# Projection matmuls beside a gated scan: two k-blocks in every slot, or four in every second slot

## What was changed

While projections are left to do (`hq < AH`), only even slots have them: slots 0, 2, 4, ... each do four k-blocks in place of two. Odd slots have none. A projection's last k-block, and its signal, come in slot 2 of its four slots in place of slot 3. The last pass, with the gate products, keeps its order. ACT's and DVE's programs are not touched, and no product, row or level is added or taken away.

```diff
@@ def pe(e), in gated @@
             for h in range(-1, AH):
                 b, hq = h % 2, h + 1
                 for s in range(12):
-                    if hq < AH:
+                    if hq < AH and s % 2 == 0:
                         o, p = s // 4, 3 * hq + s // 4
                         if s == 0:
                             wh, wl = pe_slab(e, "b")
                         if s % 4 == 0 and p >= 2:
                             e.wait_ge(*product_freed(p - 2))
                         cs = slice((1, 2, 0)[o] * P, (1, 2, 0)[o] * P + P)
-                        for k in range(2 * (s % 4), 2 * (s % 4) + 2):
+                        for k in range(2 * (s % 4), 2 * (s % 4) + 4):
                             if p == 0:
                                 e.wait_ge(*x_normed(k))
                             t = mm3(e, proj_ps[p % 2][:, :], (wh[:, k, cs], wl[:, k, cs]), (hx_hi[:, k, :], hx_lo[:, k, :]), k == 0, k == KD - 1)
-                        if s % 4 == 3:
+                        if s % 4 == 2:
                             t.then_inc(*s_prod.up())
-                    elif gate_tile(s) is not None:
+                    elif hq == AH and gate_tile(s) is not None:
                         g = gate_tile(s)
```

## What the kernel has to compute

```python
cols = h @ w_in_b[j]                       # h: 512 x 1024
q, f, iv = cols[..., :w], cols[..., w:2*w], cols[..., 2*w:3*w]
log_f = jnp.logaddexp(jnp.log(lb), jnp.log1p(-lb) + jax.nn.log_sigmoid(f))
k = (1.0 - lb) * jax.nn.sigmoid(-f)
o = gla_chunk_scan(sh(q, B_KEY), sh(k, B_KEY), sh(iv, B_VAL), sh(log_f, B_KEY))
...
# S_t = diag(f_t) S_{t-1} + k_t^T v_t ; o_t = q_t S_t
# of the second block, whose columns are worked out beside the scan:
mod_x = jnp.split((jax.nn.silu(c) @ ada_w[layer] + ada_b[layer])[:, None, :], 6, axis=-1)
```

## The kernel as it stood

| | |
|---|---|
| median of 3 runs | 3338.55 us (3336.28 to 3343.43) |
| profiled execution, its own time | 3330.64 us |
| its span | 3328.9 us |
| busy, share of the span | PE 93%, PEld 83%, DVE 47%, ACT 36%, POOL 5% |
| 893 to 1165 us | PE busy 260.73 of 272.00 us, DVE 167.00, ACT 137.41; DMA 200 GB/s |
| the same stretch, granted TensorE clock | 1.00 |

### Its profile

How to read it: one execution, slowest core, us unless ns; L and a number is a source line. 1 busy time by engine, 2 the same in 40 slices (tenths; PEclk the granted TensorE clock), 3 DMA queues, 4 the chain that set the end, 5 groups by cost and what they waited for, 6 DMA issues and landing times.

```text
span 3328.9 us, 48607 instructions
## 1 busy us (share of the span) xinstructions
PE 3094.3 (93%) x19880; PEld 2755.4 (83%) x19880; DVE 1580.7 (47%) x3213; ACT 1205.4 (36%) x2418; POOL 176.5 (5%) x138
## 2 busy tenths in 40 slices
PE   6999999979899988899999999999999899999997
PEld 6989999978777788888788898888887788977776
DVE  5555555454566535555546433322325444343333
ACT  3333333444454434435544422121223444332222
POOL 0000000000000020000000020202102000001111
PEclk9999999989999999999999999999999899999999
DMA  5222222222366752221111012121211100022232
GB/s 144 69 71 63 67 67 67 68 86 75 98 195 195 202 152 81 93 66 39 35 40 51 11 36 73 54 76 51 70 59 55 39 20 20 23 91 81 92 92 76
DMA packets 394284, 253.12 MB, mean 76 GB/s; under 512 B 22096, under 2 KB 379600, under 8 KB 394064
## 3 DMA queue, kind: packets, MB, share of 16 engines
q1 hardware_dynamic: 393424, 246.36, 24.9%
q0 software_dynamic: 640, 3.67, 0.3%
HBM read 247.89 MB, written 2.10 MB: 75 GB/s over the span
## 4 chain that ended last, share of the span: by engine, by line
PE 71%; DVE 15%; ACT 7%; issue 4%; DMA 2%; SPq 1%; DVEq 0%; POOLq 0%; POOL 0%; ACTq 0%
PE proj L393 9%; PE proj L395 9%; PE proj L394 9%; PE scores L393 6%; PE scores L395 6%; PE scores L394 6%; DVE slab_lo L358 2%; ACT slab_hi L351 2%; PE outp L1805 2%; DMA raw<-in_ada_w 2%; PE outp L2103 2%; PE tr L395 1%; PE tr L393 1%; PE tr L394 1%; PE scores L1789 1%
## 5 line engine op out<-in xcount | busy, mean ns | idle before, releaser
L358 DVE TENSOR_TENSOR slab_lo<-raw,slab_hi 128x1536 fp32r<-128x1536 f32 (+2 forms) x272 | 423.7, 1571 | 330.5 <-ACT slab_hi L351 329.8
L393 PE MATMUL proj<-slab_hi,hx_hi 128*128 128x384 f32 (+1 forms) x1576 | 550.4, 349 | 23.8 <-DVE slab_lo L358 13.3
L395 PE MATMUL proj<-slab_hi,hx_lo 128*128 128x384 f32 (+1 forms) x1576 | 528.4, 335 | 0.0
L394 PE MATMUL proj<-slab_lo,hx_hi 128*128 128x384 f32 (+1 forms) x1576 | 527.8, 335 | 0.0
L351 ACT ACTIVATE slab_hi<-raw 128x1536 fp32r<-128x1536 f32 (+2 forms) x272 | 348.3, 1307 | 321.6 <-PE outp L395 140.1
L393 PEld LDWEIGHTS proj<-slab_hi,hx_hi 128*128 128x128 f32 x1576 | 303.4, 193 | 30.0 <-DVE slab_lo L358 14.4
L394 PEld LDWEIGHTS proj<-slab_lo,hx_hi 128*128 128x128 f32 x1576 | 303.5, 193 | 0.2
L395 PEld LDWEIGHTS proj<-slab_hi,hx_lo 128*128 128x128 f32 x1576 | 302.4, 192 | 0.0
L393 PE MATMUL proj<-hx_hi,slab_hi 128*128 128x512 f32 x480 | 196.1, 408 | 1.7 <-issue 0.6
L395 PE MATMUL proj<-hx_hi,slab_lo 128*128 128x512 f32 x480 | 188.0, 392 | 0.0
L394 PE MATMUL proj<-hx_lo,slab_hi 128*128 128x512 f32 x480 | 187.1, 390 | 0.0
(11 more groups left out here) (536 smaller groups left out, 6757.9 us busy)
## 6 DMA issues: line engine op xcount, KB each, us to landing
raw<-in_ada_w SPq DMA_DIRECT2D x96, 512.0 KB, 4.0
raw<-in_ffn_w SPq DMA_DIRECT2D x176, 256.0 KB, 3.4
raw<-in_w_in_a SPq DMA_DIRECT2D x146, 256.0 KB, 3.5
raw<-in_ffn_w SPq DMA_DIRECT2D x24, 768.0 KB, 5.5
raw<-in_w_in_b SPq DMA_DIRECT2D x50, 256.0 KB, 3.5
raw<-in_w_in_ab SPq DMA_DIRECT2D x48, 256.0 KB, 3.5
raw<-in_w_in_a SPq DMA_DIRECT2D x10, 768.0 KB, 4.5
raw<-in_w_in_b SPq DMA_DIRECT2D x10, 768.0 KB, 4.6
```

The costliest lines, as they stand in the source:

```text
L358: e.tensor_tensor(lo, src, hi.bitcast(F32), ALU.subtract).then_inc(*s_lo.up())
L393: e.matmul(dst, lh, rh, start=first, stop=False)
L394: e.matmul(dst, lh, rl, start=False, stop=False)
L395: return e.matmul(dst, ll, rh, start=False, stop=last)
```

## Forecast, written ahead of the run

The bound was taken to be a 39.9 us chain of waits per head, not TensorE's products. TensorE's 2.5 us a head would nearly all return as waiting, DVE's waits saving about 1.5 us: 3337 us, range 3329 to 3342.

## Timing with the edit

The edit hardly moved the run time (+0.23%).

The changed kernel takes 3345.62 us (median of 16 runs, 3340.92 to 3354.01) against 3336.43 us for the kernel before, measured beside it (16 runs, 3332.34 to 3346.14). The ratio is 1.0023, with a 95% interval of 1.0016 to 1.0031: slower by 5 to 10 us. The profiled execution has a span of 3341.6 us, with granted clock 0.973 (before: 3328.9 us, 0.978).

What follows compares the result with a forecast made beforehand.

Steps and rivals of the forecast that it cites:

- the filled first wait: Before the first level, a lump of twelve fills TensorE's 1.47 us wait; it returns as a wait in the last slot.
- keep their period: Beside the scan, a chain of waits not running through the wide products repeats every 39.9 us, once a head.
- TensorE's gain: Beside the scan, 1.47 + 1.0 = 2.5 us a head, 17 us over seven heads, nearly all returning as last-slot wait.
- Fewer changes between product and other matmuls: On TensorE beside the scan, six switches a head go, saving up to 1 us a head.
- DVE's shorter waits for TensorE: Inside the head's loop, DVE's short waits shrink by 0.1 to 0.3 us a head, about 1.5 us in all.
- The one way to slower: In odd slots, unevenly spaced levels and transfers stall TensorE, 1 us a head; chance of slower 0.08.
- no product sets the split of the weight pieces: At the head's end, the transfer lands some 8.8 us after DVE's split starts; the split follows ACT's logs, not products.

## Afterwards

### Why the prediction was wrong

The forecast was 3337 us with a range up to 3342, a time within 0.2% of before being the likeliest. Measured were 3345.62 us, 1.0023 of before (1.0016 to 1.0031).

**The main cause.** TensorE's granted clock falls from 2.4 to 1.2 GHz at the end of some heads. The change does four k-blocks of a product in one go (a lump of twelve matmuls of 128 x 512) in every even slot, and none in the odd ones. The lump ahead of a head's first scan level fills the wait that stood there and puts TensorE ahead, so the wait moves to the modulation rows of slots 10 and 11. Behind the lump of slot 10 no wide product follows until the head's output is done. In the first head that shows it the engine did eight matmuls of two columns, a modulation row (sixteen matmuls with two columns of the array), a wait of 1.19 us, and then ran the next row and the head's output at the lower level: 3.96 us in place of 2.41 from the start of the row to ACT's copy of the output. These matmuls are in the loop that sets the head's period. Six added product-sized matmuls in that wait, all else of the change kept, gave 3336.5 us (ratio to before 0.9996, where the changed kernel beside it had 1.0021) and the full clock at the end of all seven heads. That is the test that carries the cause.

The traces agree, in six executions. The period is from one ACT copy of a head's output to the next, the scan from the first product beside it to the copy of the last head's output:

| kernel | heads of 7 with clock below 1.00 at their end | periods of heads at full clock there, us | periods of the others, us | scan, us | ratio to before |
|---|---|---|---|---|---|
| before | 0 | 39.67 to 40.15 | none | 359.0 | 1 |
| changed | 3 | 39.51, 40.12, 40.27 | 41.02, 41.08, 41.87 | 366.0 | 1.0023 |
| changed, again | 5 | 39.71, 40.01 | 40.59, 41.79, 41.88, 42.25 | 369.1 | 1.0021 |
| changed, with six added matmuls in slot 11 | 0 | 39.62 to 40.48 | none | 362.1 | 0.9996 |
| lumps in slots 0, 2, 4 and 6, two k-blocks in each of 8 to 11 | 5 | 39.76, 39.92 | 41.13, 41.87, 42.13, 42.25 | 372.5 | 1.0016 |
| two k-blocks in each of slots 0 to 7, lumps in 8 and 10 | 0 | 39.30 to 39.38 | none | 359.8 | 0.9991 |

With the six added matmuls the scan of the one trace is 3.1 us longer than before, 2.3 of it before the first level (24.49 us in place of 22.24), so the end of the heads is restored and the start of the first is not. For the kernel on the last line, 1.2 us more at the start and 2.9 more in the last head, part of it at the lower level, take up what the shorter periods give.

Sum for the changed kernel's trace: three heads at the lower level cost 1.55, 1.44 and 1.95 us from row to copy (3.96, 3.85 and 4.36 in place of 2.41), 4.9 us together. The first level of all comes 1.3 us later after the first product (23.55 in place of 22.24 us), since the lump stands ahead of a level that had not been waited for in that head. The last head, without projections, takes 1.3 us more (62.33 in place of 60.99 us), and its parts were not taken apart. The rest of the heads' time is 0.6 us less. That makes the 7 us. In the second trace the scan is 10.1 us longer than before, and five heads at the lower level cost 7.8 us of it. How many heads fall to the lower level differs from one execution to the next (three and five in two traces of the same code), and what decides it is open.

**Step by step.** That the filled first wait would come back as a wait for the transfer of the last slots was right: 8.8 us of waits before the first levels are gone, and waits for transfers are 10.2 us, 2.4 before. That the heads would otherwise keep their period was right too: at the full clock they are within 0.6 us of before.

What failed is the price of that wait. The prediction held that nearly all of TensorE's gain comes back as waiting and that the waiting costs only its own length. I took the engine's speed behind the wait as given, from a stretch whose granted clock was 1.00 before; but a wait that moves changes what the engine did in the time before the next critical matmuls. The missing term is 1.2 to 2.0 us in each head in which the clock falls, in three to five heads of seven.

Two smaller terms did not show either. Fewer changes between product and other matmuls were to save TensorE up to 1 us a head. In the two heads of the changed kernel that ran wholly at the full clock the period less TensorE's waits is 38.1 and 38.2 us, and before it is 38.1 to 38.2 in all, so nothing was saved: from start to start, a row came 0.32 us behind a product's last matmul, but a row behind a level still came 0.2 us behind the level's last, where a product had come 0.03 us behind it. And DVE's shorter waits for TensorE were to give 1.5 us in all: the five heads at the full clock have periods of 39.9 us on average, as before.

The one way to slower that I named was stalls from uneven levels, 1 us a head. The size was near, the mechanism wrong: with the same uneven levels and the six added matmuls no loss is left in the measured time.

That no product sets the split of the weight pieces, and with it the transfer, was said too strongly in one respect. With lumps in slots 8 and 10 alone TensorE waited for a transfer in slot 11 in the first head only, the period became 39.3 us, and the chain of waits ran through TensorE's products and levels. So TensorE's own path was as long as the loop to within 0.5 us, and I had read a single chain as if nothing nearly as long ran beside it.

The Trainium skill's page "TensorE: Matmul & The Clock Gate", in the section on the clock gate, says that the low level is the default state, which activity releases, and that the ratio in the events measured there is one of two only. The trace agrees: wherever the clock was under 1.00 for a whole stretch it was 0.50 (1093 to 1098 us), and the same pair of output matmuls took 0.63 us or 0.39.

### What to carry to other kernels

When a change fills one wait of TensorE and another takes its place, look at what stands around the new wait: here 1.47 us with a wide product just ahead of them (and one row between) cost only themselves, while about 1.2 us among narrow matmuls also cost, in three and five heads of seven, the clock of the matmuls that follow, and these were on the critical loop. No run tells apart how much of that lies in the narrow matmuls and how much in the wait's length: with a product nearer, but waits of up to 2.33 us, the clock fell too. Read matmul durations and the granted clock of the few microseconds behind the wait, not the mean of the stretch (0.97 here). If the work that was moved away can't come back, a few wide matmuls of no use in the wait test the cause, and here they also took the loss away (ratio 0.9996, 0.9987 to 1.0005).

### What the runs showed of the hardware

- Adding work made a kernel faster: six 128 x 512 matmuls (1.66 us) in seven heads, 3336.5 us with them and 3344.8 without.
- The fall of the clock is not settled by the code alone. The same kernel had it at the end of three heads in one execution and of five in another.
- "PE busy" rose where TensorE was slow: 4.07 of 4.50 us at the end of a head at the lower level, with 32 matmuls, and 3.16 in one at the full level, with 48. The last row and the output, the same 30 matmuls, took 3.9 us in the one and 2.4 in the other.
